# Prompt attention spread over more blocks, gate weights loaded inside the chunk loop, high parts of the merged branches on ScalarE

### Which function is being tuned?

```python
x = x + swiglu_half_ffn(x, ffn1...)                  # 2048 -> 2 x 5632 -> 2048
h = rms_norm(x, mix_norm);  proj = h @ w_in
p_rwkv, p_att, p_gate = split(proj)
o_a = rwkv7_mixer(p_rwkv, ...)                       # 16 heads of 64; output times sigmoid(g_low) @ g2
o_b = dilated_attention(q, k, v, ...)                # 12 heads of 64 in 3 groups (128,1) (512,4) (2048,16)
#   per head: s = q k^T * 64^-0.5, masked; p = softmax over the keys of all 3 groups; o = p v
g_a, g_b = split(sigmoid(p_gate + b_gate))
merged = g_a * (o_a @ w_branch_rwkv) + g_b * (o_b @ w_branch_attn)
x = x + merged @ w_out
x = x + swiglu_half_ffn(x, ffn2...)
```

### What was edited?

- Prompt attention: scores stay in block 10 + 3r of round r, the transposes move from 11 + 3r to 12 + 3r, and the values from 12 + 3r to 14 + 3r, which is after the scores of round r + 1. ScalarE's copies move with them. New waits guard the shared PSUM banks and `pt`.
- Three steps of the sample group's attention move one block later.
- `g2a`, `g2b` are loaded at points inside the loop that spills the gate blocks, before the state `pwkv` is stored; for this `g2a` and `gn` change places in memory.
- In `ba`, the copy to `mghi` moves from VectorE to ScalarE one block later, and the subtraction that makes `mglo` follows it there. Half of the sigmoids move from the `bb` to the `ba` loop.

```diff
@@ -504,8 +504,8 @@
         gates = put("gates", at_d, [2 * DT, T])
         oah = put("oah", at_d + 33792, [RT, T], F32R)
         oal = put("oal", at_mix + 32 * tile, [RT, T], F32R)
-        g2a, g2b = put("g2a", at_mix + 40 * tile, [D_RW]), put("g2b", at_mix + 40 * tile + 4096, [D_RW])
-        gn = put("gn", at_x + 12672, [2, T])
+        g2a, g2b = put("g2a", at_x + 12672, [D_RW]), put("g2b", at_mix + 40 * tile, [D_RW])
+        gn = put("gn", at_mix + 40 * tile + 4096, [2, T])
 
         mghi, mglo = put("mghi", at_mix, [DT, T], F32R), put("mglo", at_mix + DT * tile, [DT, T], F32R)
         mg = put("mg", at_d + 42240, [2, T])
@@ -570,7 +570,7 @@
             "mean_pe", "cen_done", "csq_done", "var_pe", "std_done", "bonus_in", "bonus_pe", "bonus_out",
             "aff_in", "aff_done"))
         g_pe, g_out, oa_done = sem("g_pe"), sem("g_out"), sem("oa_done")
-        gate_done, m_done = sem("gate_done"), sem("m_done")
+        gate_done, m_done, mg_done, mg_high = sem("gate_done"), sem("m_done"), sem("mg_done"), sem("mg_high")
 
         def unit(name, n, h):
             return 2 * (FIRST[name] + n) + h + LOOK
@@ -629,13 +629,16 @@
                 gp.dma_start(side[n], stg[:, n % 2]).then_inc(spilled, 16)
                 gp.wait_ge(spilled, 16 * (n + 1))
                 gp.sem_inc(stg_free, 1)
-            gp.wait_ge(pair_done, PAIRS)
-            gp.dma_start(outs["swkv"], sst[:]).then_inc(swkv_out, 16)
-            gp.wait_ge(state_done, 1 + NCH)
-            gp.dma_start(outs["pwkv"], state[:]).then_inc(mixst, 16)
+                if n == SPILL - 4:
+                    gp.wait_ge(prep, RT)
+                    gp.dma_start(g2a[:], ins["g2a"]).then_inc(late_in, 16)
+                if n == SPILL - 2:
+                    gp.wait_ge(pair_done, PAIRS)
+                    gp.dma_start(outs["swkv"], sst[:]).then_inc(swkv_out, 16)
+                    gp.wait_ge(state_done, 1 + NCH)
+                    gp.dma_start(g2b[:], ins["g2b"]).then_inc(late_in, 16)
+                    gp.dma_start(outs["pwkv"], state[:]).then_inc(mixst, 16)
             gp.wait_ge(mixst, 32)
-            gp.dma_start(g2a[:], ins["g2a"]).then_inc(late_in, 16)
-            gp.dma_start(g2b[:], ins["g2b"]).then_inc(late_in, 16)
             gp.dma_start(gates[:, 0:SPILL], side.rearrange("t p n -> p t n")).then_inc(gates_in, 16)
             gp.wait_ge(oa_done, RT)
             gp.wait_ge(half_done, 2 * FIRST["ba"] + 1)
@@ -703,11 +706,8 @@
                     act.activation(pr[:, 2], pr[:, 0], ACT.Exp, scale=-DECAY)
                     act.activation(pr[:, 0], pr[:, 0], ACT.Exp, scale=DECAY).then_inc(decay_done, 1)
                 for hh in range(HPG):
-                    base = 10 + 3 * hh
-                    if m == base + 2:
+                    if m == 13 + 3 * hh:
                         probs_act(hh)
-                    elif m == base + 3:
-                        values_act(hh)
                 hi("rkv", m, 1)
                 if m == 2:
                     act.wait_ge(u_pe, 1)
@@ -735,7 +735,7 @@
                 elif m == 5:
                     act.wait_ge(u_vec, 2)
                     act.activation(ss, ss, ACT.Exp).then_inc(u_act, 1)
-                elif m == 6:
+                elif m == 7:
                     act.wait_ge(u_pe, 4)
                     for g in range(3):
                         nk = KEYS[g]
@@ -743,7 +743,7 @@
                                        ACT.Copy)
                     act.activation(pnew[:], A4[1][:, 0:AT * DEC].rearrange("p (t b) -> p t b", b=DEC), ACT.Copy
                                    ).then_inc(u_act, 1)
-                elif m == 8:
+                elif m == 9:
                     act.wait_ge(vtok_pe, 1)
                     for q in range(3):
                         ins_ = act.activation(vtok[:].rearrange("p q n -> p (q n)")[:, 512 * q:512 * q + 512], A4[1 + q][:],
@@ -752,6 +752,8 @@
                 for hh in range(HPG):
                     if m == 10 + 3 * hh:
                         exp_act(hh)
+                    elif m == 14 + 3 * hh:
+                        values_act(hh)
 
             for n in range(SPILL0):
                 hi("gates", n, 0)
@@ -801,12 +803,24 @@
                 ahead("bb", n, i, split_hi)
                 if n == 0:
                     evicted(act, "gates", 2 * DT - 1)
-                for q in range(2):
-                    m = (1 - q) * DT + n + BODY * i
-                    act.activation(gates[:, m], gates[:, m], ACT.Sigmoid,
-                                   bias=par[:, bass.ds(PAR["bg"][0] + m, 1)]).then_inc(gate_done, 1)
+                opened(DT + n + BODY * i)
+
+            def opened(m):
+                act.activation(gates[:, m], gates[:, m], ACT.Sigmoid,
+                               bias=par[:, bass.ds(PAR["bg"][0] + m, 1)]).then_inc(gate_done, 1)
+
+            def high(m, slot):
+                act.wait_ge(mg_done, m + 1)
+                act.activation(mghi[:, m], mg[:, slot], ACT.Copy).then_inc(mg_high, 1)
+
+            def gate_a(n, i):
+                ahead("ba", n, i, split_hi)
+                opened(n + BODY * i)
+                if n or not isinstance(i, int):
+                    high(n - 1 + BODY * i, (n - 1) % 2)
             walk(act, "bb", gate, BODY)
-            walk(act, "ba", lambda n, i: ahead("ba", n, i, split_hi))
+            walk(act, "ba", gate_a, BODY)
+            high(DT - 1, (DT - 1) % 2)
 
             def residual(n, i):
                 ahead("out", n, i, split_hi)
@@ -922,7 +936,7 @@
                     dve.reciprocal(smx, smx)
                     dve.drain()
                     dve.tensor_tensor(ss, ss, wide, ALU.mult).then_inc(u_vec, 1)
-                elif m == 7:
+                elif m == 8:
                     dve.wait_ge(u_act, 5)
                     dve.wait_ge(u_pe, 5)
                     dve.tensor_tensor(pnew[:], pnew[:], qkv[:, 2 * AT:3 * AT, SEQ:T], ALU.mult)
@@ -975,23 +989,26 @@
                 ahead("bb", n, i, split_lo)
                 block_done(dve, "bb", n, i)
                 m = n + BODY * i
-                dve.wait_ge(gate_done, 2 * n + 1 + 2 * BODY * i)
+                dve.wait_ge(gate_done, n + 1 + BODY * i)
                 dve.tensor_tensor(gates[:, DT + m], gates[:, DT + m], result("bb", n)[:, 0:T], ALU.mult).then_inc(evac, 1)
             walk(dve, "bb", merge_b)
 
             def merge_a(n, i):
                 ahead("ba", n, i, split_lo)
+                m = n + BODY * i
+                if n or not isinstance(i, int):
+                    low(m - 1, (n - 1) % 2)
                 block_done(dve, "ba", n, i)
-                m = n + BODY * i
-                dve.tensor_tensor(mg[:, 0], gates[:, m], result("ba", n)[:, 0:T], ALU.mult).then_inc(evac, 1)
+                dve.wait_ge(gate_done, DT + n + 1 + BODY * i)
+                dve.tensor_tensor(gates[:, m], gates[:, m], result("ba", n)[:, 0:T], ALU.mult).then_inc(evac, 1)
                 dve.drain()
-                dve.tensor_tensor(mg[:, 1], mg[:, 0], gates[:, DT + m], ALU.add)
-                dve.drain()
-                dve.tensor_copy(mghi[:, m], mg[:, 1])
-                dve.drain()
-                dve.tensor_tensor(mglo[:, m], mg[:, 1], mghi[:, m].bitcast(F32), ALU.subtract).then_inc(m_done, 1)
-            dve.wait_ge(gate_done, 2 * DT)
-            walk(dve, "ba", merge_a)
+                dve.tensor_tensor(mg[:, n % 2], gates[:, m], gates[:, DT + m], ALU.add).then_inc(mg_done, 1)
+
+            def low(m, slot):
+                dve.wait_ge(mg_high, m + 1)
+                dve.tensor_tensor(mglo[:, m], mg[:, slot], mghi[:, m].bitcast(F32), ALU.subtract).then_inc(m_done, 1)
+            walk(dve, "ba", merge_a, BODY)
+            low(DT - 1, (DT - 1) % 2)
 
             dve.wait_ge(x_back, 16)
 
@@ -1270,19 +1287,18 @@
                     sample_scores()
                 elif m == 4:
                     sample_rows()
-                elif m == 6:
+                elif m == 7:
                     sample_columns()
-                elif m == 7:
+                elif m == 8:
                     sample_values()
-                elif m == 8:
+                elif m == 9:
                     value_rows()
                 for hh in range(HPG):
-                    base = 10 + 3 * hh
-                    if m == base:
+                    if m == 10 + 3 * hh:
                         scores(hh)
-                    elif m == base + 1:
+                    elif m == 12 + 3 * hh:
                         probs(hh)
-                    elif m == base + 2:
+                    elif m == 14 + 3 * hh:
                         values(hh)
                 block_pe("rkv", m, (2, 3))
                 if 2 <= m < 2 + RT:
@@ -1420,7 +1436,9 @@
                 pe.wait_ge(vtok_done, 1)
                 pe.wait_ge(kk_root, RT)
             else:
-                pe.wait_ge(value_out, hh)
+                pe.wait_ge(prob_out, hh)
+                if hh > 1:
```

(5 more changed lines are left out.)

### What did one profiled run look like?

One profiled execution on the slowest core, in us unless ns is written; L12 is line 12 of the kernel. 1 busy time (PEld: TensorE's weight loads), 2 busy tenths in 40 slices (PEclk: granted clock), 3 DMA queues, 4 the chain that ended last, 5 costly groups with the idle time before them and its releaser, 6 DMA issues.

```text
span 2487.3 us, 57990 instructions
## 1 busy us (share of the span) xinstructions
PE 2418.7 (97%) x23350; PEld 2383.5 (96%) x23350; DVE 1482.2 (60%) x2087; ACT 969.3 (39%) x1217; POOL 81.4 (3%) x134
## 2 busy tenths in 40 slices
PE   7999999999999999878999989999999999999999
PEld 7999999999999998778999979999999999999999
DVE  6555555545566686655655566775655455555554
ACT  5333333333345543333222235444433333333333
POOL 0000000000012000000000000011000000000000
PEclk9999999999999998789999999999999999999999
DMA  6665566555557543223422254665555555555555
GB/s 232 208 228 195 187 227 225 182 179 185 178 167 253 189 164 136 90 77 110 148 82 79 91 203 130 197 209 177 186 181 182 180 183 178 184 179 184 179 167 173
DMA packets 122611, 428.26 MB, mean 172 GB/s; under 512 B 14296, under 2 KB 20568, under 8 KB 121440
## 3 DMA queue, kind: packets, MB, share of 16 engines
q1 hardware_dynamic: 117504, 393.49, 46.3%
q0 software_dynamic: 4960, 32.61, 3.8%
HBM read 415.17 MB, written 21.33 MB: 175 GB/s over the span
## 4 chain that ended last, share of the span: by engine, by line
PE 90%; DVE 4%; ACT 2%; DMA 2%; DVEq 1%; issue 1%; SPq 0%; POOL 0%; ACTq 0%; POOLq 0%
PE bank L258 28%; PE bank L259 27%; PE bank L260 27%; PE bank L1208 4%; DVE wlo L231 2%; ACT whi L225 1%; DMA raw<-in_weights 1%; DMA out_pwkv<-state 0%; DVEq L987 0%; DVE nrm L1035 0%; PE bank L1436 0%; PE bank L1404 0%; DMA x<-in_x 0%; PE bank L1527 0%; PE bank L1546 0%
## 5 line engine op out<-in xcount | busy, mean ns | idle before, releaser
L231 DVE TENSOR_TENSOR wlo<-raw,whi 128x1024 fp32r<-128x1024 f32 (+3 forms) x794 | 913.5, 1155 | 676.7 <-ACT whi L225 673.6
L258 PE MATMUL bank<-hhi,whi 128*128 128x264 f32 x4048 | 1173.4, 290 | 12.5 <-DVE hlo L294 12.5
L225 ACT ACTIVATE whi<-raw 128x1024 fp32r<-128x1024 f32 (+3 forms) x794 | 793.6, 1001 | 953.6 <-PE bank L260 905.1
L259 PE MATMUL bank<-hlo,whi 128*128 128x264 f32 x4048 | 1156.4, 286 | 0.0
L260 PE MATMUL bank<-hhi,wlo 128*128 128x264 f32 x4048 | 1154.5, 285 | 0.0
L258 PEld LDWEIGHTS bank<-hhi,whi 128*128 128x128 f32 x4048 | 772.2, 191 | 24.4 <-DMA ones<-in_ones 12.5
L259 PEld LDWEIGHTS bank<-hlo,whi 128*128 128x128 f32 x4048 | 772.8, 191 | 0.9
L260 PEld LDWEIGHTS bank<-hhi,wlo 128*128 128x128 f32 x4048 | 768.5, 190 | 0.0
L258 PE MATMUL bank<-mhi,whi 128*128 128x264 f32 x1408 | 399.5, 284 | 0.0
L260 PE MATMUL bank<-mhi,wlo 128*128 128x264 f32 x1408 | 398.9, 283 | 0.0
L259 PE MATMUL bank<-mlo,whi 128*128 128x264 f32 x1408 | 398.9, 283 | 0.0
(11 more groups left out here) (279 smaller groups left out, 1789.0 us busy)
## 6 DMA issues: line engine op xcount, KB each, us to landing
raw<-in_weights SPq DMA_DIRECT2D x666, 512.0 KB, 3.3
raw<-in_weights SPq DMA_DIRECT2D x64, 384.0 KB, 3.1
out_skv<-in_cache POOLq DMA_DIRECT2D x16, 512.0 KB, 3.8
raw<-in_weights SPq DMA_DIRECT2D x32, 256.0 KB, 2.7
raw<-in_weights SPq DMA_DIRECT2D x32, 192.0 KB, 2.5
side<-stg POOLq DMA_DIRECT2D x18, 132.0 KB, 3.5
gates<-side POOLq DMA_DIRECT2D x1, 2376.0 KB, 11.8
x<-in_x SPq DMA_DIRECT2D x4, 528.0 KB, 7.0
```

Of the source, the lines that this page charges most:

```text
L225: act.activation(whi[:, u % RING, 0:n], raw[:, u % RING, 0:n], ACT.Copy).then_inc(hi_done, 1)
L231: dve.tensor_tensor(wlo[:, s, 0:n], raw[:, s, 0:n], whi[:, s, 0:n].bitcast(F32), ALU.subtract).then_inc(lo_done, 1)
L258: pe.matmul(bank[:, 0:T], hi, xhi[:, k], start=(k == 0), stop=False)
L259: pe.matmul(bank[:, 0:T], hi, xlo[:, k], start=False, stop=False)
```

### What were the times without the change?

| | before |
|---|---|
| median of 3 runs | 2492.74 us (2491.86 to 2494.72) |
| profiled execution, own time | 2489.07 us |
| span of its profile | 2487.3 us |
| TensorE (PE) busy | 2418.7 us, 97% |
| VectorE (DVE) busy | 1482.2 us, 60% |
| ScalarE (ACT) busy | 969.3 us, 39% |
| mean granted TensorE clock | 0.983 |

### What happened to the run time?

Faster: a run takes 1.3% less time than it did.

| | before | after |
|---|---|---|
| median | 2492.3 us (2490.59 to 2494.72, 4 runs) | 2459.08 us (2455.89 to 2462.51, 4 runs) |
| profiled execution, own time | 2489.07 us | 2462.51 us |
| span of its profile | 2487.3 us | 2460.7 us |
| TensorE busy | 2418.7 us, 97% | 2408.8 us, 98% |
| mean granted clock | 0.983 | 0.985 |

The ratio is 0.9865 (95% interval 0.985 to 0.9881): 33.2 us less by the medians. The profiled execution of the kernel after is the slowest of its four, so the two traces show 26.6 us of it.

A forecast was written before the change was run, and what follows sets the result against it. The prediction took TensorE to set the end, other engines mattering only where it waits. Savings of 29 + 5 + 4.5 + 7 + 1, given as 46 us, from 2492.7 us gave 2447 us, range 2428 to 2466 us.

The forecast's parts named there:

- Attention: Prompt attention woven into the projection stretch: rounds 27 to 29 us apart, three intervals give 29 us, last round's tail 5.
- this wait of 9.3 us: TensorE's wait for copied transposed probabilities in prompt attention: should largely stay, with the next scores waiting instead of the values.
- Clock: TensorE's granted clock of 0.83 instead of 1.00 in part of the attention stretch: comes back in part as gaps shrink.
- Gate weights: TensorE's 8.0 us wait for the gate weights: loads no longer behind the state's stores give about 7 us.
- Sample steps: Sample group's attention steps moved later: removing TensorE's wait for its softmax gives 4.5 us plus little clock.
- High parts on ScalarE: Merged high parts moved to ScalarE: at most 1 us, since TensorE hardly waits there.
- The slower side: VectorE falls behind on splits; new masked-score wait and later values cost over 44 us; about 2500 us; slower: chance 0.02.

### Why the prediction came out as it did

The main cause of the gain is the wider spacing of prompt attention: with that part alone the kernel took 2471.77 us against 2493.68 us, 21.9 us less. The rest is the earlier load of the gate weights, 13.4 us less when done alone (2480.25 us). The forecast of 2447 us, with a range of 2428 to 2466 us, had the right direction, and 2459.08 us lies in the range; but of its 46 us (its terms add up to 46.5) only 33.2 came. Two terms of the sum were too large, prompt attention and the sample steps; the gate weights brought more than forecast, but not enough to make up for them.

**Attention: 34 us forecast, 21.9 us measured.** This is the step that failed. The prediction said that the scores would now wait for the copied probabilities where the values had, and that this wait of 9.3 us would stay at about its size, so that rounds would be 27 to 29 us apart and three intervals would give back 29 us, the tail of the last round 5 us. The place of the wait was right. Its size was 21.3 us in three waits, and the rounds are 34.0 us apart. The 37.9 us that the prediction started from run to the ninth transpose of the last round; between first transposes it was 37.4 us. So the three intervals gave back 10.1 us, and what lies behind the last round's first transpose went from 29.4 to 20.6 us, 8.8 us: the miss is in the intervals. ScalarE's list shows why (kernel after, start, duration, and the idle time before with its releaser):

```profile
1082.49 1.99 ACT L225 ACTIVATE whi<-raw 128x1024 fp32r<-128x1024 f32 x2
1089.78 0.52 ACT L656 ACTIVATE rkv<-pst,nmu 128x264 f32<-128x264 f32 x1 [5.30 <-DVE pst L864]
1090.20 0.41 ACT L705 ACTIVATE pr<-pr 128x264 f32<-128x264 f32 x1
1090.51 0.41 ACT L706 ACTIVATE pr<-pr 128x264 f32<-128x264 f32 x1
1090.82 0.41 ACT L707 ACTIVATE pr<-pr 128x264 f32<-128x264 f32 x1
1091.13 1.23 ACT L849 ACTIVATE pt<-bank 128x384 f32<-128x384 f32 x3
```

and TensorE's, for the same round:

```profile
1079.23 1.15 PE L1456 MATMUL bank<-cst,sc 128*128 128x128 f32 x9
...
1092.41 1.65 PE L1444 MATMUL bank<-qkv 64*128 64x128 f32 x6 [6.24 <-ACT pt L849]
```

and VectorE's, for the result that the token shift (L656) waits for:

```profile
1088.18 1.22 DVE L231 TENSOR_TENSOR wlo<-raw,whi 128x1024 fp32r<-128x1024 f32 x1
1089.32 0.42 DVE L864 TENSOR_TENSOR pst<-bank,rstd 128x264 f32<-128x264 f32 x1
```

The transposes were done by 1080.4 us. The copies began at 1091.1 us, since in ScalarE's program they stand behind a token shift that waits for VectorE (5.30 us idle) and three exponentials. VectorE came to that block's result only at 1089.3 us, behind a weight split and, ahead of that, the recurrence work of the block before. TensorE reaches the scores and stands there.

This order was there before the change too. The same round in the kernel before, TensorE and ScalarE:

```profile
1078.79 2.18 PE L1436 MATMUL bank<-cst,sc 128*128 128x128 f32 x9 [4.86 <-DVE sc L1081]
1089.15 1.23 ACT L835 ACTIVATE pt<-bank 128x384 f32<-128x384 f32 x3
1090.43 0.69 PE L1445 MATMUL bank<-pt,vtok 128*64 128x128 f32 x2 [2.53 <-ACT pt L835]
```

From the start of the transposes the copies came after 10.4 us then and after 11.9 us now, and TensorE was ready for what follows them after 9.1 us then and after 6.9 us now. The transposes and the weight products behind them had run partly at the lower clock before (the nine transposes took 2.18 us, and 1.15 us now). Both differences lengthened the wait, from 2.5 to 6.2 us in this round. So a wait that was short because TensorE came late to it was read as a wait that would stay short.

When only the place of the copies was changed (to the end of the block of the transposes), the kernel took 2444.21 us, about 15 us less than the kernel after, and the wait fell to 3.9 us. So the wait came from the order in ScalarE's program, not from the amount of work. The Trainium skill, page "Perfetto Trace Analysis", section "Tensor Engine Instruction (MATMUL, LD_WEIGHTS)", states that ScalarE, VectorE and GpSimd are strict FIFO; this trace agrees, with copies whose input had been there for 10.7 us. Of the 15 us, 7.4 us lie in the attention stretch of the two traces (138.4 and 131.0 us), where another wait of 12.0 us had come up; where the rest lies is not shown. With VectorE's masks moved ahead of its recurrence work too, the rounds were 27.8 us apart, the stretch took 121.1 us and the kernel 2438.73 us: the forecast spacing was within reach of the engines' work, but not in the order of this change.

**Clock: said to come back in part.** It did. The attention stretch is shorter by 12 us of idle time and 8 us of busy time for about the same work. In the kernel after, from 1053.9 to 1067.5 us, the granted clock is at the lower level (0.50, 1.2 GHz), and the weight matmuls at 1066.5 to 1067.2 us start 0.22 us apart; from 1067.6 us it is 1.00 (2.4 GHz), and they start 0.12 us apart. The longest wait of the stretch, 9.1 us, ended at 1059.2 us, so the lower level came up during it. The Trainium skill, page "TensorE: Matmul & The Clock Gate", Part 1, states that "the default state is throttled, and activity releases the throttle"; the trace agrees in the main: the six windows of the kernel after from 1020 to 1140 us, with waits in between, have a granted clock of 0.74 to 0.96, and the next, behind the last wait, has 1.00. One of the six, 1060 to 1080 us, is busy for all of its 20 us at 0.81: the lower level outlasts the wait.

**Gate weights: 7 us forecast, 13.4 us measured alone (7 to 18 us by the interval), 10.3 us between the two traces.** The mechanism was right: the loads no longer stand behind the state's store, and the 8.0 us wait is gone. The term left out the clock: the 20 us window that held the wait had a granted clock of 0.83, and has 1.00 now.

**Sample steps: 4.5 us forecast, no gain seen.** With these steps put back, the kernel took 2457.53 us against 2459.08 us, although the 4.5 us wait was there again; the spread of the runs alone would still leave room for a few us. The waits say more. Without that wait, TensorE stood 5.8 us at the sum of squares of a removal key (L1311), for ScalarE's root (L701). The two waits for that root and the softmax had been 10.1 us before (5.6 and 4.5), and in the kernel after the waits for the root alone are 8.2 us (5.8 and 2.4): most of the wait had changed its place. With the steps put back they are 10.1 us again (5.6 and 4.5).

**High parts on ScalarE: at most 1 us forecast.** The stretch from the first `ba` to the first `out` matmul took 54.3 us before and 54.4 us after, at a granted clock of 0.97 and 0.94. The wait for the merged low parts that this part went at had been 0.2 us. It was not run alone.

**The slower side: new waits that cost more than the old ones.** The new wait for masked scores did not show in the kernel after at all; it came up (12.0 us) only once the copies were early.

### What carries over to other kernels?

When stages of a software pipeline are moved apart on one engine, move the handovers on the other engines as well: an instruction whose input is long there still waits behind whatever stands before it in its engine's program. Take the size of a wait that is to "stay" not from the old trace alone but from two times, when its producer will run and when the waiting engine will now arrive; an engine that arrives sooner waits longer. A wait that a later wait of the same chain would replace can be worth nothing, while one that stands alone can be worth more than its own length, by the clock around it (8.0 us of wait, 10.3 us of time between the traces).

### What did the runs show of the hardware?

TensorE can run at the lower clock while it is never idle: from 940 to 960 us, where the sample group's one-column products run (942 to 949 us before, 945 to 954 us after), it was busy for 20.00 of 20.00 us in both kernels, at a mean granted clock of 0.83 before and 0.74 after.

The same program can stand at different times in two traces. Up to the first scores, the kernel after and the run with ScalarE's copies moved earlier have the same program, and they began them at 1027.3 and 1020.1 us. The granted clock differs on the way, 0.74 against 0.83 from 940 to 960 us and 0.74 against 0.87 from 1000 to 1020 us, and so does a wait of TensorE for ScalarE's `wlog` (2.1 against 1.1 us); how much each is worth is not shown. One stage's start is therefore not to be read to a few microseconds from two single traces.
